# A weight stream in three SBUF rings turned into two: the low part is written over the loaded weights, and a load waits for TensorE

## The chip, the core and the metric

The kernel runs on one core of one Trainium2 chip. The metric is the device time of one execution in microseconds (us). TensorE (PE in the profile) multiplies, VectorE (DVE) and ScalarE (ACT) work on tensors in SBUF, GpSimd (POOL) and SyncE (SP) issue DMAs here. The engines run their own instruction streams in order and meet through semaphores.

## What is computed

One step of a hybrid decoder layer for 256 prompt tokens and 8 sample tokens, 264 columns in all, with model width 2048: a mixer (a short gated convolution beside 8 heads of retention), then PEER, a retrieval of single-neuron experts by product keys, and three RMS norms.

```python
proj = jnp.einsum('btd,de->bte', rmsnorm(x, norm_mix_g), w_in)
...                                    # gated convolution and retention
x = x + jnp.einsum('bte,ed->btd', y, w_out)
q = jnp.einsum('td,de->te', xb, w_q)   # PEER: scores against sub_keys, top 16 of 128 twice
...                                    # idx: 16 experts for each of 8 heads, gate: their softmax
act = jax.nn.gelu(jnp.einsum('td,thkd->thk', xb, u_tab[idx]))
x = x + jnp.einsum('thk,thkd->td', gate * act, v_tab[idx])
```

The kernel gathers no expert. It multiplies all 16384 rows of `u_tab` with all tokens, applies the gates as a matrix that is nearly all zero, and multiplies with all of `v_tab`.

## The kernel before

All weights stream through SBUF once, as 688 halves of a tile. A half is eight 128x128 blocks of fp32, 512 KB. Each product is taken in three TensorE passes for accuracy: the weights are split into a high part and the rest, and so are the activations.

Three rings of four slots hold the stream, 16 KB in each partition for each ring: `raw` (as loaded), `whi` (high part), `wlo` (low part). The life of half n is this:

1. SyncE waits for `lo_done` (in `fetch`, L434 and L435) and issues the DMA into `raw`.
2. ScalarE, in `hi_half`, waits for the landing (`raw_full`) and for `half_used` of half n-4, and casts `raw` into `whi` (L512).
3. VectorE, in `lo_half`, waits for `hi_done` and writes `wlo = raw - whi` (L1012).
4. TensorE, in `half`, waits for `lo_done` and runs 24 matmuls (L733, L734, L735), the last of which raises `half_used`.

Two halves make a tile. The order on each engine is written out by hand. Both ScalarE and VectorE call `ahead(r, k)`, which treats halves 2k+2 and 2k+3, the next tile, and only then their other work for tile k. The stages in the order of time, with their halves:

- heads: 8 heads of 4 tiles (halves 0 to 63). The products of a head's tiles leave through VectorE (`rotate`, L1084 to L1087), and the attention of the head before runs between the tiles. At a head's end VectorE computes `deviation` (L1124), ScalarE its square `gnorm` (L599), and TensorE sums it (`variance`, L812).
- conv, out and query tiles (halves 64 to 175), then 64 U tiles (halves 176 to 303), which leave through a GELU on ScalarE into `hid`. VectorE meanwhile finds the top experts, a bit of work at a time between two splits.
- eight rounds of 8 U tiles and 8 V tiles (halves 304 to 559), then eight rounds of 8 V tiles (halves 560 to 687). Each half of a V tile fills one of four PSUM banks, and VectorE adds the bank to `acc` (`add_out`, L1557), which frees it. TensorE waits for the bank four halves later.

In a V round VectorE's code for tile k is the following, with `weigh_lo` (L1551) preparing the weights of the next round:

```python
ahead(r, k)
weigh_lo(g + 1, k, 1 - buf)
if k:
    add_pair(r, k - 1)
if b0 is not None:
    batches_at(k, SHORT_SLOTS, QUARTERS - 1, b0)
```

`batches_at` makes one-hot rows of the chosen experts (L1506, L1515), which TensorE multiplies after the tile (L905), and takes the gates back (L1525). These batches run after the tiles named in `BSLOTS`, `MORE_SLOTS`, `LATE_SLOTS` and `SHORT_SLOTS`. The V rounds 11 to 15 (counted from 0) have none.

Of the kernel before, what the change touches and what calls it, by code (L numbers as in the profile page):

```python
# [20 lines left out]
F32 = mybir.dt.float32  # L21
F32R = mybir.dt.float32r
# [6 lines left out]
P = 128  # L29
# [12 lines left out]
HALF = 8  # L42
HCOLS = HALF * P
RING = 4
# [134 lines left out]
def build(nc, halves, xT, conv_state, ret_state, norm_mix, conv_w, gn_g, gn_b, norm_ffn, keysT, norm_fin,  # L179
          consts, out_yT, out_conv, out_pret, out_sret):  # L180
    with ExitStack() as ctx:
        def sb(name, shape, dt=F32, scope=ctx):
            return scope.enter_context(nc.sbuf_tensor(name, shape, dt))

        def sem(name):
            return ctx.enter_context(nc.semaphore(name))


        raw = sb("raw", [P, RING, HALF, P])
        whi = sb("whi", [P, RING, HALF, P], F32R)  # L190
        wlo = sb("wlo", [P, RING, HALF, P], F32R)
        xhi = sb("xhi", [P, CH, T], F32R)
        xlo = sb("xlo", [P, CH, T], F32R)
        acc = sb("acc", [P, CH, T])
# [135 lines left out]
        lo_done = sem("lo_done")  # L330
        half_used = sem("half_used")
# [73 lines left out]
        def u_tile(g):  # L405
            return W_U0 if isinstance(g, int) and g == 0 else W_MAIN + (g - 1) * TILES_ROUND

        def v_tile(g):
            last = isinstance(g, int) and g == GROUPS - 1
            return W_MAIN + g * TILES_ROUND + (0 if last else GROUP)  # L410


        @block.sync
        def _(sp):
            def x_block(c):
                sp.dma_start(acc[:, 4 * c:4 * c + 4, :], xT[:, 4 * c:4 * c + 4, :]).then_inc(x_in[c], 16)

            def first_half(s):
                sp.dma_start(raw[:, s], halves[s]).then_inc(raw_full[s], 16)

            sp.dma_start(gains[:, 0, :], norm_mix).then_inc(gain_in, 16)
            x_block(0)
            first_half(0)
            x_block(1)
            x_block(2)
            first_half(1)
            x_block(3)
            first_half(2)
            sp.dma_start(keep[:], consts[:, 0:KEEP]).then_inc(keep_in, 16)
            first_half(3)  # L430

            def fetch(n, at):
                for s in range(RING):
                    sp.wait_ge(lo_done, n + s - (RING - 1))  # L434
                    sp.dma_start(raw[:, s], halves[at + s]).then_inc(raw_full[s], 16)  # L435

            turns = 2 * GROUP // RING
            with sp.Fori(1, 2 * (C_LEAD + GROUP) // RING) as r:
                fetch(r * RING, r * RING)
            with sp.Fori(1, LEAD) as g:  # L440
                for i in range(turns):
                    fetch(2 * (C_LEAD + g * GROUP) + i * RING, 2 * u_tile(g) + i * RING)
            with sp.Fori(0, LEAD) as g:
                n = 2 * (C_MAIN + g * TILES_ROUND)
                for i in range(turns):
                    fetch(n + i * RING, 2 * u_tile(g + LEAD) + i * RING)
                for i in range(turns):
                    fetch(n + 2 * GROUP + i * RING, 2 * v_tile(g) + i * RING)
            with sp.Fori(LEAD, GROUPS - 1) as g:
                for i in range(turns):  # L450
                    fetch(2 * (C_TAIL + (g - LEAD) * GROUP) + i * RING, 2 * v_tile(g) + i * RING)
            g = GROUPS - 1
            for i in range(turns):
                fetch(2 * (C_TAIL + (g - LEAD) * GROUP) + i * RING, 2 * v_tile(g) + i * RING)
            for c in range(4):
                sp.wait_ge(y_out, c + 1)
                sp.dma_start(out_yT[:, 4 * c:4 * c + 4, :], acc[:, 4 * c:4 * c + 4, :]).then_inc(stored, 16)
            sp.wait_ge(stored, 4 * 16)
            sp.wait_ge(conv_stored, 16)
            sp.wait_ge(st_stored, 32 * HEADS)  # L460
# [1233 lines left out]
```

## Time and profile before

| | us |
|---|---|
| median of 3 runs | 2257.62 (2256.97 to 2257.82) |
| profiled execution | 2255.14 |
| its span, first to last instruction | 2253.6 |
| PE busy | 2202.5 |
| DVE busy | 1466.2 |
| ACT busy | 881.5 |

Busy time is time in which an engine ran instructions. The profiled execution is a run of its own, 1.5 us longer than its span and 2.5 us shorter than the median. Its granted TensorE clock was 0.988 of full speed in the mean.

### The profile page before, as it was taken

The page shows a single profiled execution, that of the slowest core. Times are in us where ns is not written, and L with a number is a line of the kernel's source. Part 1 is how long each engine was busy: PE and PEld are TensorE (multiplying, and loading weights), DVE is VectorE, ACT ScalarE, POOL GpSimd, SP SyncE. Part 2 cuts the span into 40 slices and gives each one's busy share as a digit, 9 for nine tenths or more (in the row PEclk, how much of TensorE's full clock was granted, in tenths as well). Part 3 has the DMA queues.
Part 4 walks back from the last instruction along what each step waited for, and adds up shares of the span by engine and source line. Part 5 has one row for each costly group of instructions (what it writes and reads, how often), then busy time and mean ns, then how long its engine had stood idle before and what let it go on. Part 6 is the DMA issues. An engine that isn't in the chain of part 4 may idle for free.

```text
span 2253.6 us, 51128 instructions
## 1 busy us (share of the span) xinstructions
PE 2202.5 (98%) x20233; PEld 2167.6 (96%) x20233; DVE 1466.2 (65%) x2748; ACT 881.5 (39%) x1171; POOL 33.0 (1%) x54
## 2 busy tenths in 40 slices
PE   6999999997999999999999999999999999999997
PEld 6999899997999999999999999999999999999997
DVE  5677666546788946665666565666666577765554
ACT  5444433332344433333343434333343433334433
POOL 0000000000000000000000000000000000000000
PEclk9999999998999999999999999999999999999999
DMA  6555445653445555545454445544444544455552
GB/s 224 168 181 170 142 151 186 200 168 100 156 165 186 178 177 167 162 160 174 170 175 171 169 167 179 169 169 168 167 170 161 188 160 160 168 168 179 176 178 104
DMA packets 104279, 379.38 MB, mean 168 GB/s; under 512 B 12320, under 2 KB 12576, under 8 KB 103872
## 3 DMA queue, kind: packets, MB, share of 16 engines
q1 hardware_dynamic: 100512, 365.28, 48.1%
q0 software_dynamic: 3616, 11.86, 1.7%
q8 instruction: 122, 2.00, 0.3%
q14 instruction: 29, 0.24, 0.0%
HBM read 370.06 MB, written 6.96 MB: 167 GB/s over the span
## 4 chain that ended last, share of the span: by engine, by line
PE 85%; DVE 2%; ACT 0%; issue 0%; DVEq 0%; ACTq 0%
PE bank L733 27%; PE bank L734 27%; PE bank L735 27%; PE bank L905 4%; PE bank L868 1%; DVE pair L1046 0%; DVE stats L1029 0%; PE bank L851 0%; DVE acc L1619 0%; PE bank L761 0%; DVE xlo L1053 0%; DVE xhi L1051 0%; PE bank L791 0%; DVE stats L1037 0%; DVE stats L1031 0%
## 5 line engine op out<-in xcount | busy, mean ns | idle before, releaser
L733 PE MATMUL bank<-xhi,whi 128*128 128x264 f32 x4224 | 1220.2, 289 | 23.1 <-DVE wlo L1012 12.0
L1012 DVE TENSOR_TENSOR wlo<-raw,whi 128x1024 fp32r<-128x1024 f32 x688 | 828.9, 1222 | 585.4 <-ACT whi L512 583.6
L734 PE MATMUL bank<-xlo,whi 128*128 128x264 f32 x4224 | 1201.9, 285 | 0.0
L735 PE MATMUL bank<-xhi,wlo 128*128 128x264 f32 x4224 | 1201.3, 284 | 0.0
L512 ACT CAST whi<-raw 128x1024 fp32r<-128x1024 f32 x688 | 708.3, 1048 | 798.8 <-PE bank L735 795.2
L733 PEld LDWEIGHTS bank<-xhi,whi 128*128 128x128 f32 x4224 | 799.9, 189 | 35.7 <-DVE wlo L1012 16.7
L734 PEld LDWEIGHTS bank<-xlo,whi 128*128 128x128 f32 x4224 | 801.0, 190 | 1.1
L735 PEld LDWEIGHTS bank<-xhi,wlo 128*128 128x128 f32 x4224 | 796.8, 189 | 0.0
L733 PE MATMUL bank<-wexp_hi,whi 128*128 128x264 f32 x1024 | 293.2, 286 | 0.0
L735 PE MATMUL bank<-wexp_hi,wlo 128*128 128x264 f32 x1024 | 290.6, 284 | 0.0
L734 PE MATMUL bank<-wexp_lo,whi 128*128 128x264 f32 x1024 | 290.1, 283 | 0.0
L734 PEld LDWEIGHTS bank<-wexp_lo,whi 128*128 128x128 f32 x1024 | 193.0, 188 | 0.0
L733 PEld LDWEIGHTS bank<-wexp_hi,whi 128*128 128x128 f32 x1024 | 192.6, 188 | 0.0
L735 PEld LDWEIGHTS bank<-wexp_hi,wlo 128*128 128x128 f32 x1024 | 192.2, 188 | 0.0
L660 ACT ACTIVATE hid<-bank 128x264 f32 (+1 forms) x128 | 49.5, 387 | 245.0 <-PE bank L735 245.0
L1557 DVE TENSOR_TENSOR acc<-bank,acc 128x264 f32<-128x264 f32 x256 | 99.9, 426 | 56.7 <-PE bank L735 56.6
L905 PE MATMUL bank<-gated,onehot 128*128 128x32 bf16 x3168 | 95.0, 177 | 0.0
L905 PEld LDWEIGHTS bank<-gated,onehot 128*128 128x128 bf16 x3168 | 85.5, 96 | 4.9
L1506 DVE TENSOR_TENSOR onehot<-iota,i2T 128x1408 bf16<-128x1408 bf16 x96 | 85.0, 885 | 0.0
L1515 DVE TENSOR_TENSOR gated<-onehot,stats 128x352 bf16<-128x352 bf16 x288 | 80.6, 335 | 0.0
L733 PE MATMUL bank<-yhi,whi 128*128 128x264 f32 x256 | 75.6, 295 | 0.0
L735 PE MATMUL bank<-yhi,wlo 128*128 128x264 f32 x256 | 72.6, 284 | 0.0
(195 smaller groups left out, 1076.5 us busy)
## 6 DMA issues: line engine op xcount, KB each, us to landing
raw<-halves SPq DMA_DIRECT2D x688, 512.0 KB, 3.3
s_old<-ret_state POOLq DMA_DIRECT2D x8, 512.0 KB, 6.0
ret_sample<-s_new POOLq DMA_DIRECT2D x8, 512.0 KB, 3.9
acc<-xT SPq DMA_DIRECT2D x4, 528.0 KB, 6.8
yT<-acc SPq DMA_DIRECT2D x4, 528.0 KB, 2.7
tables<-shape_constants POOLq DMA_DIRECT2D x1, 1584.0 KB, 7.4
hid<-keysT POOLq DMA_DIRECT2D x1, 1024.0 KB, 6.1
ret_prompt<-state POOLq DMA_DIRECT2D x8, 64.0 KB, 2.4
```

The lines of the kernel that those rows point to most:

```text
L512: nc.scalar.copy(whi[:, s], raw[:, s]).then_inc(hi_done, 1)
L660: nc.scalar.activation(hid[:, slot_of(g, k)], bank[b][:, 0:T].unsqueeze(1), ACT.Gelu)\
L733: nc.tensor.matmul(out, whi[:, s, c], mh[c], start=start and c == 0, stop=False)
L734: nc.tensor.matmul(out, whi[:, s, c], ml[c], start=False, stop=False)
L735: mm = nc.tensor.matmul(out, wlo[:, s, c], mh[c], start=False, stop=stop and c == HALF - 1)
L868: mm = nc.tensor.matmul(bank[4 + b][0:n, t * NK:(t + 1) * NK], qs[:, b, t0:t0 + n], keys_sb[:, j, :], start=True, stop=True)
L905: mm = nc.tensor.matmul(o, onehot2[:, e, t], gated1[:, e, part, t], start=part == 0, stop=part == PARTS - 1)
L1012: v.tensor_tensor(wlo[:, s], raw[:, s], whi[:, s].bitcast(F32), ALU.subtract).then_inc(lo_done, 1)
L1506: return v.tensor_tensor(out.rearrange("p t (a d) -> p t a d", d=2), ids.rearrange("p (a d) -> p a d", d=2).unsqueeze(1).to_broadcast(shap ...
L1515: last = v.tensor_tensor(gated1[:, e, part].rearrange("p t (a d) -> p t a d", d=2), onehot1[:].rearrange("p t (a d) -> p t a d", d=2), gat ...
L1557: v.tensor_tensor(acc[:, j, :], bank[off % BANKS][:, 0:T], acc[:, j, :], ALU.add)\
```

## The change

The memory of `raw` and of `wlo` becomes the same: the ring `raw` is allocated in a scope that is closed at once, and `wlo` is allocated in its place. VectorE's subtraction then reads a slot and writes its result over it. The slot is in use until TensorE has multiplied with it, so `fetch` waits for `half_used` of half n-4 in place of `lo_done` of half n-4. Nothing else differs: no instruction is added, removed or moved on any engine. All buffers behind the rings lie 16 KB lower in each partition.

```diff
-        raw = sb("raw", [P, RING, HALF, P])
+
+        load = ExitStack()
+        raw = sb("raw", [P, RING, HALF, P], F32, load)
+        load.close()
+        wlo = sb("wlo", [P, RING, HALF, P], F32R)
         whi = sb("whi", [P, RING, HALF, P], F32R)
-        wlo = sb("wlo", [P, RING, HALF, P], F32R)
...
             def fetch(n, at):
                 for s in range(RING):
-                    sp.wait_ge(lo_done, n + s - (RING - 1))
+                    sp.wait_ge(half_used, n + s - (RING - 1))
                     sp.dma_start(raw[:, s], halves[at + s]).then_inc(raw_full[s], 16)
```

## Rows read from the trace of the kernel before

**Rows 1.** The page: span, busy times, granted clock in 40 slices

```profile
span 2253.6 us, 51128 instructions
PE 2202.5 (98%) x20233; PEld 2167.6 (96%) x20233; DVE 1466.2 (65%) x2748; ACT 881.5 (39%) x1171; POOL 33.0 (1%) x54
...
PEclk9999999998999999999999999999999999999999
```

**Rows 2.** The waits, whole span: who waited for whom, us in total, times, longest

```profile
ACT whi L512 <- PE bank L735: 795.2, 428, 2.9
DVE wlo L1012 <- ACT whi L512: 583.6, 374, 6.8
...
ACT whi L512 <- DMA raw<-halves: 3.0, 1, 3.0
```

**Rows 3.** V round 13, DVE's timeline: start us, duration us, instruction [idle before <-releaser]

```profile
2099.51 1.23 DVE L1012 TENSOR_TENSOR wlo<-raw,whi 128x1024 fp32r<-128x1024 f32 x1 [1.68 <-ACT whi L512]
2100.65 0.43 DVE L1551 TENSOR_TENSOR xlo<-hid,xhi 128x264 fp32r<-128x264 f32 x1
2100.99 0.77 DVE L1557 TENSOR_TENSOR acc<-bank,acc 128x264 f32<-128x264 f32 x2
2102.41 1.23 DVE L1012 TENSOR_TENSOR wlo<-raw,whi 128x1024 fp32r<-128x1024 f32 x1 [0.65 <-ACT whi L512]
...
2106.79 0.42 DVE L1557 TENSOR_TENSOR acc<-bank,acc 128x264 f32<-128x264 f32 x1
```

**Rows 4.** The same stretch on ACT and on SP's queue

```profile
2098.42 1.05 ACT L512 CAST whi<-raw 128x1024 fp32r<-128x1024 f32 x1 [1.85 <-PE bank L735]
...
2101.32 1.05 ACT L512 CAST whi<-raw 128x1024 fp32r<-128x1024 f32 x1 [1.54 <-PE bank L735]
2104.22 1.05 ACT L512 CAST whi<-raw 128x1024 fp32r<-128x1024 f32 x1 [1.85 <-PE bank L735]
...
2100.91 9.03 SPq L435 DMA_DIRECT2D raw<-halves  x4
```

**Rows 5.** DMA issues of the whole span; then landings in V rounds 11, 12, 13, 14, then in the heads

```profile
raw<-halves SPq DMA_DIRECT2D x688, 512.0 KB, 3.3
...
DMA to landing us min/median/max: 3.2/4.3/4.4
...
DMA to landing us min/median/max: 3.0/3.2/4.3
...
DMA to landing us min/median/max: 3.0/3.3/4.5
...
DMA to landing us min/median/max: 3.1/4.3/4.4
...
DMA to landing us min/median/max: 3.1/3.8/4.6
```

**Rows 6.** End of a head: timelines of ACT, DVE and PE, then waits from 130 to 266 us

```profile
137.84 0.38 ACT L534 COPY swapped<-bank 64x264 f32<-64x264 f32 x1 [3.48 <-PE bank L735]
...
139.71 2.36 DVE L1012 TENSOR_TENSOR wlo<-raw,whi 128x1024 fp32r<-128x1024 f32 x2 [4.02 <-ACT whi L512]
...
143.59 0.43 ACT L599 ACTIVATE gnorm<-dev 128x264 f32<-128x264 f32 x1 [2.97 <-DVE dev L1124]
...
144.07 0.71 PE L812 MATMUL bank<-gnorm,keep 128*128 128x264 f32 x2
...
PEld bank L812 <- ACT gnorm L599: 0.9, 4, 0.2
```

**Rows 7.** V tiles of round 3, ACT's casts before and after one batch on PE

```profile
1421.87 1.05 ACT L512 CAST whi<-raw 128x1024 fp32r<-128x1024 f32 x1 [1.85 <-PE bank L735]
1424.77 1.05 ACT L512 CAST whi<-raw 128x1024 fp32r<-128x1024 f32 x1 [1.85 <-PE bank L735]
1428.62 1.05 ACT L512 CAST whi<-raw 128x1024 fp32r<-128x1024 f32 x1 [2.80 <-PE bank L735]
```

**Rows 8.** Windows: stretch, us, busy us (instructions) of PE, PEld, DVE, ACT, POOL, clock, DMA share, GB/s

```profile
270.00:425.00 155.00, 150.99 (x1184) 147.80 (x1185) 104.00 (x200) 56.36 (x58) 1.45 (x2) 0.96 0.48 160
...
545.00:653.00 108.00, 107.02 (x827) 101.10 (x825) 79.41 (x331) 39.86 (x74) 0.00 (x0) 0.96 0.45 148
653.00:842.00 189.00, 188.59 (x1554) 187.69 (x1555) 144.64 (x419) 78.32 (x106) 8.49 (x16) 1.00 0.54 181
```

## The prediction, made before the changed kernel ran

> **What bounds the kernel now.** I read the page first: PE is busy 2202.5 of 2253.6 us at nearly full clock [rows 1], so whatever makes PE stand still is added to the time. Then the waits. They show that the weight stream is paced backwards from PE: ScalarE's cast waits 428 times for PE to give back a `whi` slot, the subtraction on VectorE waits for that cast, and only once, for 3.0 us, did a cast wait for its load [rows 2]. So today's loads arrive well ahead. The question is what happens when they no longer do.
>
> The timelines of V round 13 show one turn of the ring [rows 3, 4]. Casts come 2.90 us apart, which is one half on PE, so a tile takes 5.80. The cast at 2098.42 starts the moment PE frees the slot of the second half of a tile; call this instant 0. The subtraction starts at 1.09, `weigh_lo` at 2.23, the two additions at 2.57, and the first addition, 0.42 long, is over at 3.0. The load into the next slot goes out at 2100.91, 0.17 after the subtraction ended (2099.51 plus 1.23) [rows 3, 4]. A load lands 3.3 us after its issue in the median, and in single rounds 3.2 to 4.3 [rows 5].
>
> **The change, part by part.** The new memory layout adds no instruction. I cost the subtraction that writes over its own input at its present 1.23 us; no row here shows one that writes in place. If it took 0.1 us more or less, the sums below would move by 0.1 in each stall, 1 to 2 us in all, which the range covers.
>
> The new wait is the whole change. The load of half n is issued when half n-4 is used, where it used to go out when half n-4 was split. Its landing used to lie in front of the cast's start. Now the cast starts at 0.17 (SyncE) plus 3.3 (landing) plus up to 0.1 (two more reactions, my estimate from the 0.04 between a cast's end and the subtraction's start [rows 3, 4]), so 3.57 after PE frees the slot, against 0 before.
>
> Is PE itself starved? From instant 0 PE has three halves left, 8.7 us. The split of the new half is ready at 3.57 plus 1.09 plus 1.23, which is 5.9. That leaves 2.8 us of cover. By weights alone nothing is lost, and with the slowest usual landing (4.3) 1.8 us are left.
>
> But work is queued behind the split on VectorE, and PE waits for some of it. Two places matter.
>
> *V rounds without batches (11 to 14).* Behind the split of half 2k+3 stand `weigh_lo` and the additions of tile k-1. They free the banks that PE needs to start tile k+1. Instant 0 is the end of tile k-1, so PE wants the bank after one tile, at 5.80. Before, the addition ended at 3.0, 2.8 us early. Now it ends at 3.57 plus 3.0, which is 6.57, 0.77 late. The delay recurs with every second tile: the start of tile k+1 is tied to the end of tile k-1, so two tiles take 5.80 plus 6.57 in place of 11.60. In a round, tile 1 finds its banks free, since the additions of the last tile of a round are made before the next split. So the delay is paid four times a round. With a landing of 3.3 that is 3.1 us a round and 12.3 for four rounds; with 4.3 it is 1.77 each time and 28.3 in all. The medians of these four rounds were 4.3, 3.2, 3.3 and 4.3 [rows 5], which give 7.1, 2.7, 3.1 and 7.1. I take 20. Round 15 prepares no next round and its code adds each bank directly behind its own half's turn; I take 0 for it.
>
> The Trainium skill has a rule that speaks against this change (SBUF — State Buffer, "The DMA setup-cost knee"): every transfer pays a roughly fixed 2 us, mostly for the confirmation of the last byte, and takes about 2 us plus bytes over 436 GB/s. For these 512 KB the rule gives 3.2 us, an estimate. The trace's 3.3 agrees [rows 5], and its sum for four rounds would be 10.7 in place of 12.3.
>
> *V tiles beside batches.* A batch gives PE 0.95 us more (3.85 against 2.90 between casts) [rows 7], so one batch between the end of tile k-1 and the start of tile k+1 makes it 6.75, two make it 7.7. In rounds 0 to 6 no `weigh_lo` stands between, so the bank is free at 6.57 less 0.34, which is 6.23. One batch covers that at a landing of 3.3, by 0.5, and at 4.3 is 0.5 short. With `BSLOTS` one V tile of a round (tile 11, no batch after it or after tile 10) is uncovered: 6.23 less 5.80 is 0.43, four rounds 1.7. Round 7 has no batch among its U tiles, and there the weights of the first V tile wait for the split: again 0.4. Together 2. For landings near 4.3 I add 4: some 60 V tiles lie beside one batch only; if all landed at 4.3, every second one would pay 0.5, 15 us, and I take a quarter of that. Bounds 0 and 15.
>
> *The ends of the heads.* PE ends the third tile of a head at about 137.84, where `swapped` starts, and the sum of `gnorm` on PE starts at 144.07 [rows 6]: 6.23 later, when the fourth tile is done. The second of the two subtractions starts at 140.85 (139.71 plus 2.36 less 1.22); behind it stand `rotate`, `deviation` and, on ACT, `gnorm`, which ends just as PE gets there. PE's wait for it is 0.2 a head [rows 6], so there is no slack. From the subtraction's start to PE's sum are 3.22. Now the subtraction can't start before 3.57 plus 1.09, which is 4.66, and the sum at 7.88: 1.65 late. Seven heads have it: 11.6. With a landing of 4.3 it is 2.65, or 18.6. The loads here landed at 3.8 in the median, but they went out in pairs close together, as the two subtractions that released them do [rows 6]; in future they are at least one half apart, so I stay near the low end and take 12.
>
> *All other stages.* In the conv, out, query and U tiles the banks are freed later than one tile ahead or by ScalarE, and the split has its 2.8 us of cover. VectorE is busy 104 of 155, 79 of 108 and 145 of 189 us in them [rows 8], so a split delayed once can catch up. I cost them at 0. If that cover were gone, in the query and first U tiles above all, a delay of 1 us in each of 48 tiles would be 48 us; this is one of the rivals. At the start of the kernel and in its last round casts come later than their loads would under the new rule, so 0 there too.
>
> **The sum.** 20 (rounds 11 to 14), 2 and 4 (other V tiles) and 12 (heads) are 38 us. Against the profiled execution, 2255.14, that is 2293. The median of the runs stands 2.5 above the profiled one, so I predict 2295. With all terms at their low ends: 12.3, 2, 0 and 11.6, which is 26 and 2283. At their high ends, 28.3, 4, 15 and 18.6, it is 66 and 2324.
>
> **The rivals.**
>
> *Covered (not slower, 2257.6).* The load is hidden anyway: PE has 8.7 us of weights in hand and the new turn takes 5.9. For it speaks the slack of the weights, and that DMAs are busy only half the time. It decides if nothing that PE needs stands behind the split, or if a landing took under 2.5 us in the V rounds (6.57 less 0.77 is 5.80) and under 1.7 in the heads. The shortest landing shown is 3.0 [rows 5]. That leaves only a misreading of the order of additions and splits. A shift within 0.2% is about what a measurement of this kernel can't tell from no change.
>
> *Long landings and lost cover (2335).* Landings settle near 4.3 everywhere, as in rounds 11 and 14, and VectorE's queue in the query and U tiles does not catch up: 66 plus about 12, a quarter of the 48 above. It speaks for it that 4.3 comes in runs, against it that most rounds show 3.2 or 3.3.
>
> *One place only (2272).* The heads or the V rounds turn out to have slack that I don't see. With the heads alone it is 12 to 14 us.
>
> *Faster (2250).* Loads no longer go out in close pairs, so each lands sooner, and their traffic disturbs the other engines' accesses less. But only one cast ever waited for a landing, 3.0 us [rows 2]. Nothing here could pay for more than that.
>
> **Chances.** Stalls in both places, within 2278 to 2322: 0.74. Long landings and lost cover: 0.11. One place only: 0.08. Covered: 0.05. Faster: 0.02. The range that holds the time 8 times in 10 is 2273 to 2324. By sides: faster by over 0.2% 0.02, within 0.2% 0.05, slower by over 0.2% 0.93.
>
> **What the profile of the changed kernel would show.** The cast's idle time is released by the load, some 600 times, where it was PE. SyncE's queue waits for PE. In rounds 11 to 14 PE waits for VectorE's `acc` before every second tile, 0.8 to 1.8 us each, and casts start 3.6 us or more after PE frees the slot. In the heads PE waits for `gnorm` 1.6 us or more, seven times. Conv, out, query and U tiles keep their length. The prediction is wrong if PE waits for `wlo` itself, if the batched rounds lose as much as the bare ones, or if the landings change with their new rhythm.

## The result and the profile after

The changed kernel takes 2311.88 us (median of 4 runs, 2305.38 to 2316.39) where the kernel before takes 2257.6. The ratio is 1.0239, with a 95% interval of 1.0214 to 1.0264: slower by 54 us. The prediction was 2295, in a range of 2273 to 2324. The execution that was profiled is the longest of the four, 2316.39 us, so the differences read from its profile below are some 4 us above those of the median.

The page of the changed kernel shows a span of 2314.8 us against 2253.6 [rows 1]. From L193 on, line numbers are 3 higher than before. The rows are the span, busy times, clock, the chain that ended last, and the two groups of the split and the cast.

```profile
span 2314.8 us, 51128 instructions
PE 2224.9 (96%) x20233; PEld 2181.4 (94%) x20233; DVE 1472.9 (64%) x2748; ACT 899.5 (39%) x1171; POOL 33.0 (1%) x54
...
PEclk9999989998999999999999999999999999999999
...
PE 76%; DMA 5%; DVE 3%; issue 2%; ACT 1%; DVEq 0%; SPq 0%; ACTq 0%
...
L1015 DVE TENSOR_TENSOR wlo<-raw,whi 128x1024 fp32r<-128x1024 f32 x688 | 838.4, 1223 | 734.8 <-ACT whi L515 733.3
...
L515 ACT CAST whi<-raw 128x1024 fp32r<-128x1024 f32 x688 | 720.9, 1049 | 1090.8 <-DMA raw<-halves 1081.9
```

The instruction counts are the same. The subtraction over its own input takes 1223 ns in the mean. PE has 22 us more busy time for the same work, and the loads now stand in the chain that ended last, with 5%. The waits of the whole span (us, times, longest), then SyncE's own, show who paces the stream:

```profile
ACT whi L515 <- DMA raw<-halves: 1081.9, 585, 7.6
...
PE bank L736 <- DVE acc L1560: 20.3, 25, 1.9
...
PE bank L815 <- ACT gnorm L602: 19.1, 8, 2.6
...
PE bank L736 <- DVE wlo L1015: 10.8, 1, 10.8
...
PE bank L736 <- DVE wexp_lo L1554: 2.9, 3, 1.3
...
SPq L438 <- PE bank L738: 1873.1, 684, 26.3
```

The cast used to wait for PE 428 times and for a load once [rows 2]. Now it waits for a load 585 times, and the load waits for PE. PE's wait for `wlo`, 10.8 us once, stood there before (12.0 in two). The wait for `acc` is new. The wait for `gnorm` was there once, for 1.5 us, behind the last head; seven of 2.35 to 2.61 us have joined it. These are the two that the prediction named. A third and smaller one is new as well: three times, for 2.9 us together, the first V tile of a round waits for its weights, `wexp_lo`, which `weigh_lo` prepares.

The stages, measured between the instants at which PE gave back the last half of each, add up to the 61 us by which the two spans differ (the first row runs from the start of the kernel to half 111):

```
stage                                    longer, us     predicted
heads and conv (with the 7 head ends)       27.4          12
out, query and U tiles (halves 112-303)     -0.5           0
rounds 0 to 6                                7.1      }
round 7                                      1.7      }    6
rounds 8 to 10                               2.2      }
rounds 11 to 14                             22.4          20
round 15                                     1.0           0
```

In V round 13 the turn of the ring looks like this on SP, ACT, DVE and PE:

```profile
2150.02 3.23 SPq L438 DMA_DIRECT2D raw<-halves  x2
...
2153.58 1.06 ACT L515 CAST whi<-raw 128x1024 fp32r<-128x1024 f32 x1 [2.15 <-DMA raw<-halves]
...
2154.67 1.23 DVE L1015 TENSOR_TENSOR wlo<-raw,whi 128x1024 fp32r<-128x1024 f32 x1 [1.98 <-ACT whi L515]
2155.82 0.43 DVE L1554 TENSOR_TENSOR xlo<-hid,xhi 128x264 fp32r<-128x264 f32 x1
2156.16 0.76 DVE L1560 TENSOR_TENSOR acc<-bank,acc 128x264 f32<-128x264 f32 x2
...
2155.36 0.28 PE L738 MATMUL bank<-xhi,wlo 128*128 128x264 f32 x1
2156.72 0.38 PE L736 MATMUL bank<-xhi,whi 128*128 128x264 f32 x1 [1.07 <-DVE acc L1560]
2156.94 0.29 PE L737 MATMUL bank<-xlo,whi 128*128 128x264 f32 x1
```

The load goes out at 2150.02, and the cast starts 3.56 later. Split, `weigh_lo` and the first addition follow as before [rows 3], and PE starts the next tile at 2156.72, after the first addition (0.42 long) has ended at 2156.58. PE's matmuls follow one another every 0.12 us, so without the wait this one would have started at 2155.48. The stall costs 1.24 at its start, and 0.10 more because the first matmul takes 0.22 to the next one, not 0.12.

The end of head 4 in the changed kernel, on DVE, ACT and PE:

```profile
186.14 1.23 DVE L1015 TENSOR_TENSOR wlo<-raw,whi 128x1024 fp32r<-128x1024 f32 x1 [1.61 <-ACT whi L515]
...
188.89 0.42 ACT L602 ACTIVATE gnorm<-dev 128x264 f32<-128x264 f32 x1 [2.79 <-DVE dev L1127]
...
189.37 1.25 PE L815 MATMUL bank<-gnorm,keep 128*128 128x264 f32 x2 [2.49 <-ACT gnorm L602]
```

And two windows behind it (us, busy us of PE, PEld, DVE, ACT and POOL, clock, DMA share, GB/s):

```profile
189.40:193.00 3.60, 3.60 (x16) 3.11 (x17) 2.63 (x3) 2.20 (x3) 0.00 (x0) 0.54 0.11 43
193.00:196.00 3.00, 3.00 (x27) 3.00 (x26) 2.33 (x6) 2.01 (x4) 0.00 (x0) 1.00 0.00 0
```

PE stands still for 2.49 us before the sum of `gnorm`, and then the granted clock is 0.54 for 3.6 us, which is the lower of its two levels, 1.2 GHz, for nearly all of it. The same two matmuls took 0.71 before [rows 6] and take 1.25 now. This was not in the prediction. The sums of `gnorm` came 30.6 us apart before and come 34.6 apart here: 2.5 of the 4.0 are the standstill, and the other 1.5 the lower clock.

The V rounds have one such stretch. In round 11 PE waits 1.92 us for `acc`, until 2051.48, and shortly behind it stands this window:

```profile
2053.00:2056.40 3.40, 3.40 (x18) 3.40 (x17) 1.52 (x2) 1.36 (x2) 0.00 (x0) 0.50 0.01 6
```

### The profile page after: what moved, and what is told of

It reads as the page before. It is cut to its first block, busy times and chain, and to the rows that moved or that the text cites. A ratio compares the mean times of both kernels' runs of the same rounds, so it can differ in the third digit from the quotient of the medians.

```text
span 2314.8 us, 51128 instructions
## 1 busy us (share of the span) xinstructions
PE 2224.9 (96%) x20233; PEld 2181.4 (94%) x20233; DVE 1472.9 (64%) x2748; ACT 899.5 (39%) x1171; POOL 33.0 (1%) x54
## 4 chain that ended last, share of the span: by engine, by line
PE 76%; DMA 5%; DVE 3%; issue 2%; ACT 1%; DVEq 0%; SPq 0%; ACTq 0%
PE bank L736 25%; PE bank L737 24%; PE bank L738 24%; DMA raw<-halves 5%; PE bank L908 3%; ACT whi L515 1%; PE bank L871 1%; DVE acc L1560 0%; DVE pair L1049 0%; DVE xlo L1554 0%; DVE stats L1032 0%; PE bank L854 0%; ACT xhi L687 0%; DVE acc L1622 0%; DVE wlo L1015 0%
## 5 line engine op out<-in xcount | busy, mean ns | idle before, releaser
L1015 DVE TENSOR_TENSOR wlo<-raw,whi 128x1024 fp32r<-128x1024 f32 x688 | 838.4, 1223 | 734.8 <-ACT whi L515 733.3
L515 ACT CAST whi<-raw 128x1024 fp32r<-128x1024 f32 x688 | 720.9, 1049 | 1090.8 <-DMA raw<-halves 1081.9
```

The source lines that it names most:

```text
L515: nc.scalar.copy(whi[:, s], raw[:, s]).then_inc(hi_done, 1)
L1015: v.tensor_tensor(wlo[:, s], raw[:, s], whi[:, s].bitcast(F32), ALU.subtract).then_inc(lo_done, 1)
```

## The experiments

Every run is compared with the kernel before on the same chip. Its median was 2254.79 us beside the wait alone, the eight slots, the additions and the rotation, and 2255.92 beside the other four. The changed kernel itself did not run there; where a difference from it is given, the run with the wait alone stands in for it, unless the text says otherwise.

### The wait alone, in three rings

```diff
-                    sp.wait_ge(lo_done, n + s - (RING - 1))
+                    sp.wait_ge(half_used, n + s - (RING - 1))
```

> Three rings as before, only the load's wait is changed from lo_done to half_used. Theory A (the load's latency now lies in front of the cast): as slow as the changed kernel, 2305 to 2316 us, PE waits before the gnorm sum about 2.5 us in seven heads and for acc in V rounds 11 to 14. Theory B (writing the low part over its own input, or the new places of the buffers, costs time): close to the kernel before, 2258 us, with the rest of the 54 us staying with the shared memory.

Measured: 2308.66 us (2303.33 to 2309.24), ratio 1.0229 (1.0212 to 1.0246). The interval overlaps that of the changed kernel. The shared memory and the in-place subtraction are not the cause; the wait is. By its profile V rounds 11 to 14 are 18.8 us longer than before, and heads and conv 21.8. Its casts wait for loads as in the changed kernel (whole span):

```profile
ACT whi L512 <- DMA raw<-halves: 1067.2, 567, 6.4
```

This run also shows a head end with a quick load. The landing of the load issued at 213.5 us, which holds up the second split at the end of head 5:

```profile
DMA to landing us min/median/max: 3.3/3.3/3.3
```

The split and PE's sum of `gnorm` in the timelines:

```profile
217.91 1.23 DVE L1012 TENSOR_TENSOR wlo<-raw,whi 128x1024 fp32r<-128x1024 f32 x1 [0.78 <-ACT whi L512]
...
221.14 0.49 PE L812 MATMUL bank<-gnorm,keep 128*128 128x264 f32 x1 [1.54 <-ACT gnorm L599]
```

And the window behind them:

```profile
221.00:225.00 4.00, 3.86 (x30) 3.56 (x31) 2.13 (x2) 3.08 (x6) 0.00 (x0) 1.00 0.31 112
```

With a landing of 3.3 PE waits 1.54 and keeps its clock. The head's predicted stall of 1.65 was nearly right for that landing. In the seven heads of this run PE waited 1.5 to 2.6 us, where 2.5 was expected in all of them, and the lower clock stood behind three of the seven, not six. Shorter waits and fewer such stretches go with the smaller loss of its heads. In the changed kernel the load for this place took 4.2 at head 4, and PE waited 2.49:

```profile
DMA to landing us min/median/max: 4.2/4.2/4.2
```

### The low part in place, in a ring of eight slots

```diff
-        raw = sb("raw", [P, RING, HALF, P], F32, load)
+        raw = sb("raw", [P, 2 * RING, HALF, P], F32, load)
...
-        wlo = sb("wlo", [P, RING, HALF, P], F32R)
+        wlo = sb("wlo", [P, 2 * RING, HALF, P], F32R)
...
-                    sp.wait_ge(half_used, n + s - (RING - 1))
+                    sp.wait_ge(half_used, n + s - (2 * RING - 1))
```

The slots of `raw` and `wlo` are then counted modulo eight wherever they are used.

> Low part still written in place, but that ring has eight slots, so the load waits for half n-8; whi keeps four. The memory is that of the kernel before, 48 KB. Theory A: loads land ahead again, casts wait for PE, 2256 to 2259 us. Theory B: the subtraction over its own input still costs, so it stays well above 2258, up to 2312.

Measured: 2256.21 us (2253.52 to 2258.28), ratio 1.0001 (0.9992 to 1.0011). The load again has more than a turn to land, and the casts wait for PE as in the kernel before. The waits:

```profile
ACT whi L521 <- PE bank L744: 799.4, 429, 4.1
DVE wlo L1022 <- ACT whi L521: 584.1, 374, 6.2
```

The split's group, which writes in place here:

```profile
L1022 DVE TENSOR_TENSOR wlo<-raw,whi 128x1024 fp32r<-128x1024 f32 x688 | 828.4, 1222 | 585.9 <-ACT whi L521 584.1 <-DVE acc L1567 0.3 <-issue 0.3
```

The split waited 583.6 us for the cast in the kernel before and 584.1 here [rows 2], and 1222 ns is no more than the 1.22 to 1.23 us that it took there [rows 3]. Writing over the input costs nothing that these runs can show.

### Only the first loop of loads

Three rings; of the loads in `fetch`, those of the first loop (halves 4 to 191) wait for `half_used`, the others for `lo_done`.

```diff
-            def fetch(n, at):
+            def fetch(n, at, sem_=lo_done):
...
-                    sp.wait_ge(lo_done, n + s - (RING - 1))
+                    sp.wait_ge(sem_, n + s - (RING - 1))
...
-                fetch(r * RING, r * RING)
+                fetch(r * RING, r * RING, half_used)
```

> Three rings; the loads of halves 4 to 191 (heads to the first U tiles) wait for half_used, the rest for lo_done as before. Theory A: only the heads lose, 7 times 4 us and 1 us in the conv tiles, so 2255 plus 27 is 2282 us with V rounds at 46.4 us. If the losses of heads and V rounds depend on each other, it differs from 2282 by more than 5.

Measured: 2278.33 us (2275.68 to 2282.39), ratio 1.0098 (1.0081 to 1.0115). That is 22 us for the heads' side, 27 by its profile, which is of the longest of its four executions, and V rounds 11 to 14 take 46.4 us each, as in the kernel before. In the run with the wait alone the rounds 0 to 15 lost 32 us by its profile; 22 and 32 are the 54 us of that run. The two losses are separate and add up.

### Additions between the splits

```diff
-                    ahead(r, k)
-                    weigh_lo(g + 1, k, 1 - buf)
+                    lo_half(r, 2 * k + 2)
                     if k:
                         add_pair(r, k - 1)
+                    lo_half(r, 2 * k + 3)
+                    weigh_lo(g + 1, k, 1 - buf)
```

and the same in `rounds` with `add_tile`.

> The changed kernel, but VectorE adds the banks of tile k-1 between the two splits of step k in place of behind both. Theory A: V rounds 11 to 14 go back from about 52 to 46.4 us each (22 us in all) and the V tiles beside batches give back some 11 us; the heads keep their loss; 2312 less 33 is 2279 us. A rival of it, that PE is starved for weights there and not for banks, expects no change, 2312.

Measured: 2285.36 us (2282.25 to 2289.72), ratio 1.0129 (1.0112 to 1.0146), 23 us less than the run with the wait alone on the same chip, not 33. By stage, V rounds 11 to 14 fall from the changed kernel's 53.7, 51.3, 51.7 and 51.2 us to 46.4, 47.2, 47.2 and 47.2. PE's waits in those four rounds, in the changed kernel and then in this one:

```profile
PE bank L736 <- DVE acc L1560: 16.4, 16, 1.9
```

```profile
PE bank L736 <- DVE xlo L1554: 1.9, 4, 0.5
```

16 waits in four rounds are the four a round that the prediction counted. They are gone. What is left, once a round, is the first tile of the next round, which waits for `weigh_lo`, and that still stands behind the late split. By their profiles the rounds 0 to 15 are 34.4 us longer than before in the changed kernel and 5.3 here, so 29 of the expected 33 came back. The rest of the shortfall lies in the heads: heads and conv lost 29.5 us here and 21.8 in the run with the wait alone.

### Rotation before the second split

```diff
-                    ahead(r, 3)
+                    lo_half(r, 8)
                 if att:
                     dve.wait_ge(o_done, h)
                 if tiles:
                     tile_done(r, 2)
                     rotate(qT, 2, "cosq", "sinq", h * 2 + 1)
                 if att:
                     deviation(h - 1)
+                if tiles:
+                    lo_half(r, 9)
```

> The changed kernel, but in a head VectorE rotates q and computes the deviation before the second split of its last step. Theory A: PE's wait before the gnorm sum goes, 2.5 us in seven heads, and with it the stretches of 3.4 us at half clock behind it, 1.5 us each; 7 times 4 is 28, so 2284 us. If the half clock has another cause than the wait, only 17 us come back, 2295.

Measured: 2301.33 us (2298.16 to 2303.84), ratio 1.0202 (1.0185 to 1.0219). That is 7 us less than the run with the wait alone, and the two intervals overlap a little; neither 28 nor 17 came back. The waits of PE from 80 to 265 us say why:

```profile
PE bank L792 <- DVE v_diag L1105: 7.0, 5, 2.3
...
PE bank L815 <- ACT gnorm L602: 0.7, 1, 0.7
```

The wait before `gnorm` went as expected, and another took its place: `v_diag`, an operand of the attention, stands behind the next late split at the start of the following head. It had been hidden behind the first stall. The expectation looked at one wait, and the queue held two. Nor did the lower clock go. It stands behind two of the new waits, of 2.29 us until 91.69 and of 1.14 us until 128.16, for longer than behind any of the old ones:

```profile
92.00:102.00 10.00, 10.00 (x34) 7.23 (x33) 7.08 (x10) 1.31 (x2) 2.33 (x3) 0.50 0.10 32
129.60:136.20 6.60, 6.60 (x23) 4.70 (x22) 4.99 (x7) 1.31 (x2) 1.16 (x2) 0.50 0.05 19
```

### All three orders

As the two runs above, and at the start of a head:

```diff
-                    ahead(r, 0)
+                    hi_half(r, 2)
                 if att:
                     act.wait_ge(turned, h)
                     nc.scalar.copy(v_tok[:], bank[4][:, 0:2 * P].rearrange("p (c e) -> p c e", c=2))
                     nc.scalar.copy(vs_tok[:], bank[4][0:NSAMPLE, 2 * P:3 * P]).then_inc(tok_ready, 1)
                 if norm:
                     root(h)
+                if tiles and not first:
+                    hi_half(r, 3)
```

and on VectorE `lo_half(r, 2)`, `attention_in(h - 1)`, `lo_half(r, 3)` in this order.

> The changed kernel with three orders altered: additions between the splits, rotation of q and deviation before the second split, and at a head's start the copies of v, the root and the attention's operands before the second cast and split. Theory A: each place where PE waited for work queued behind a late split is gone, so about 2258 to 2262 us, with loads still landing 3.5 us after PE frees a slot. If late loads cost in other ways as well, it stays near 2275: what the two single reorderings left (2285.4 less the 7.3 of the rotation is 2278).

Measured: 2257.78 us (2256.83 to 2260.78), ratio 1.0012 (1.0002 to 1.0021). With two rings and every load as late as in the changed kernel, nearly all of the 54 us is gone. The waits of the whole span:

```profile
ACT whi L515 <- DMA raw<-halves: 1033.6, 576, 5.2
```

576 casts still wait for their loads. So nearly all of the cost was not the late load by itself but the work queued behind it. How much a late load costs with these orders, the next run tells.

### The same orders with early loads

> The kernel before (three rings, load waits for lo_done) with the three orders of the run beside it. The orders as such should cost or gain nothing where loads are early: 2253 to 2258 us. If it is faster by more than 3 us, part of what the orders give is not owed to the late loads.

Measured: 2251.24 us (2250.29 to 2252.26), ratio 0.9982 (0.9972 to 0.9992). The orders alone gain 4.7 us, 0.4 in each steady head. That is more than the 3 us of the expectation, so part of what the run above won back is not owed to the late loads. This is the fastest version, at 48 KB of rings. Against it, the two rings of the run above cost 6.5 us, 0.3%, for the 16 KB, and that is what the late loads still cost once the queues are in order. By the profiles 5.7 us of it lie in the rounds 0 to 15. There PE still waits 4.1 us in six places for what `weigh_lo` prepares for the first V tile of a round.

### Matmuls in the standstill

```diff
                 if att:
+                    if tiles:
+                        for c in range(18):
+                            nc.tensor.matmul(bank[5][:, 0:T], xhi[:, c % CH, 0:P], xhi[:, c % CH, :],
+                                             start=True, stop=True)
                     variance(h - 1)
```

> The changed kernel with 18 matmuls of 264 columns, 2.2 us, put on TensorE before the gnorm sum of each head, where it otherwise stands still for 2.5 us; their result goes to a free bank and is not used. If the stretches at half clock come from that standstill, they go from the heads and 1.5 us a head come back, some 6 to 10 us in all: 2298 to 2303. If not, the clock still falls and the time is unchanged or up, 2305 to 2316.

Measured: 2305.12 us (2300.38 to 2306.56), ratio 1.0216 (1.0199 to 1.0233). The sum of `gnorm` in head 4 on PE's timeline in this run:

```profile
182.89 0.71 PE L815 MATMUL bank<-gnorm,keep 128*128 128x264 f32 x2 [0.20 <-ACT gnorm L602]
```

The window from 140 to 200 us in this run:

```profile
140.00:200.00 60.00, 59.53 (x461) 55.62 (x459) 39.67 (x62) 25.26 (x38) 3.71 (x5) 1.00 0.44 149
```

and the same window of the changed kernel:

```profile
140.00:200.00 60.00, 54.90 (x401) 51.42 (x401) 37.76 (x63) 26.05 (x37) 2.33 (x3) 0.94 0.50 155
```

PE had nothing useful to do in the wait, yet keeping it busy keeps its clock: 1.00 against 0.94 in this window, and the two matmuls take 0.71 again. No stretch at the lower clock is left in the heads after 60 us. By the stages heads and conv are 11 us shorter than in the changed kernel's profile. The time alone does not decide: 2305.12 is above the 2298 to 2303 that was expected and just inside the 2305 to 2316 of the other case, and the intervals of the two ratios overlap. The profile carries this.

## Why the prediction held, and where its terms were off

**The pacing.** Right, and with it the cause. The cast starts 3.7 us after PE frees the slot (2149.84 to 2153.58), the prediction had 3.57. PE's matmuls waited for a split only once, 10.8 us at the start of the kernel, as before (there it was 11.3, and once 0.7 in the conv tiles); out, query and U tiles changed by -0.5 us together, as the 2.8 us of cover said.

**Rounds 11 to 14, predicted 20, measured 22.4.** The place and the count (16 stalls) were right, but the 20 rested on landings of 4.3 in two of the rounds, and the loads landed in 3.3 in the median there (row below, the changed kernel from 2038 to 2247 us). For that landing the working gave 12.3. The term that was too small is the price of one stall: 0.77 predicted, 1.34 in the one shown above, and 1.2 to 1.3 in the mean of rounds 12 to 14. Of the difference, 0.17 is the cast, which started 3.74 after PE freed the slot. The other 0.40 the prediction left out: PE's next matmul would have started 0.16 before the end of the last one (2155.48 against 2155.64), it started 0.14 after the addition's end, and its first step took 0.10 longer. Round 11 lost 7.3 us where the others lost some 5; it has the longest wait, 1.92, and the 3.4 us at half clock. Two errors of opposite sign made the sum look good: that 20 stood so near to 22.4 is in part luck.

```profile
DMA to landing us min/median/max: 3.0/3.3/4.5
```

**Other V tiles, predicted 6, measured 11.** Mostly the same term, as far as the stages tell; no run separates it here. One batch was to cover 0.5 us more than needed; a stall price 0.5 higher eats that. The uncovered tile of rounds 0, 2 and 3 cost 0.8 a round in place of 0.43, and each of rounds 8 to 10 lost 0.5 to 0.9. The wait for the weights of the first V tile, counted once at 0.4 in round 7, took 1.3 there and came in two other rounds too.

**Heads, predicted 12, measured 27.** The place, the cause and the seven occurrences were right. The size was off in two terms. First the landing: the prediction stayed near 3.3, since loads no longer go out in pairs. In the median of the heads that was so (from 70 to 265 us, the changed kernel):

```profile
DMA to landing us min/median/max: 3.2/3.4/5.7
```

But the loads at the ends of the heads, the ones that set the stall, took 4.1 to 4.4. The working for 4.3 gave 2.65 a head, and 2.35 to 2.61 were measured. What lengthens these landings is not shown. The stores and loads of the attention's states on GpSimd's queue run shortly before and partly beside them, and no run moved them. Second the clock, which the prediction left out: 1.5 us behind six of the seven stalls. The filler run shows that the standstill brings it on. The trace before already held the sign: PE stood still for 2.52 us until 270.89, waiting for `v_diag`, and from 273.2 to 286.7 the granted clock was 0.50. Both terms vary from run to run, and the heads' 27 with them: heads and conv lost 21.8 in the run with the wait alone and 29.5 with the additions moved.

**All other stages at 0.** Right within about 1 us each: the start of the kernel was 1.1 shorter, out, query and U tiles together 0.5 shorter, and round 15 lost 1.0. The conv tiles (halves 64 to 111) were 4.9 longer, but the last of the seven stalls, 2.50 until 291.5, and the lower clock behind it lie in them.

**The signs of being wrong.** One of the three came true: the landings changed with their new rhythm. In the heads the median went from 3.8 [rows 5] to 3.4, and in rounds 11 to 14, where two had stood at 4.3, it was 3.3. That took the long landings out of one term, and left them in the other.

**In place at no cost.** Right: 1222 ns in the eight-slot run, 1223 in the changed kernel.

**The rule of the Trainium skill** (SBUF — State Buffer, "The DMA setup-cost knee"), 2 us plus bytes over 436 GB/s, gave an estimate of 3.2 for a load. The median of 3.3 in the V rounds agrees; the 4.1 to 4.4 at the ends of the heads lie above it. Its sum for rounds 11 to 14, 10.7, fell short of the 22.4 mainly for the same reason as the 12.3 did, the low price per stall.

## What to carry to other kernels

Before a load is made to wait for a later event, look past the consumer of the load at what is queued behind that consumer on its engine, and at who needs it when. Enough buffered input for PE says nothing about the banks it writes to. If such a wait can't be avoided, put the work that others wait for ahead of it in the queue; here this gave back nearly all of 54 us and kept 16 KB free, at a price of 6.5 us against the same order with early loads. Look for every such piece of work at once: moving one of them only brought the next one to light. And count a stall of PE at more than the lateness of what it waits for: the overlap of its matmuls is lost too, and a stall of some 2 us may bring a stretch at half clock with it.

## What the runs showed of the hardware

Standstills of 2.35 to 2.61 us on TensorE at the ends of the heads came with the lower clock in six of seven cases in the changed kernel. The length of the standstill does not decide it alone. In the run with the wait alone two of 1.5 us kept the full clock, but so did one of 2.62 us, until 189.03, while one of 2.02 did not; in the rotation run one of 1.14 us was followed by the lower clock and one of 1.33 was not. What else decides it is not shown. In the restart after a wait for a bank that is shown above, about 0.4 us came on top of the lateness itself. VectorE's subtraction takes the same time, 1222 ns, when it writes over its own input (the eight-slot run) as its 1.22 to 1.23 us when it writes elsewhere [rows 3].
